# The first layer's attention: score heads of up to 512 keys take the two banks of the score pair in turn

### What does this kernel compute?

```python
u = rms_norm(h, norm_g) @ w_in                       # q, k, v, gate, indexer q/k/w, retention q/k/v/gate
# per block of 128 queries: the indexer scores pick 256 keys, causal by chunks of 64
logits = einsum('bqgrd,bqkgd->bqgrk', q, k_selected) * HEAD_DIM ** -0.5   # 8 heads of 64, 2 key heads
out    = softmax(logits) @ v_selected
h = h + concat([out * silu(a_gate), rms_norm(retention) * silu(r_gate)]) @ w_out
h = h + sigmoid(rms_norm(h) @ ple_gate) * (p @ ple_proj)
```

### What was edited?

Heads of up to 512 keys now alternate: even g uses the pair's left bank, with the semaphore pair 4 as before; odd g uses bank 5, the right one, with the semaphore pair 6. Heads of over 512 keys use both banks as before. A head in the right bank also waits until the newest wide head has been read (there is none during tile 0), and every wide head also waits until the newest right one has. The last bank ring LB, which uses semaphore pair 6 in the tail, starts its count where the right ring ends. `gate_ahead` waits for both rings. The order of instructions on every engine stays as it is, and no instruction that computes or copies is added or taken away.

```diff
-                rS = Ring([PS[:, 2048:3072]], ring_sems[4:5])
+                rS, rN = Ring([PS[:, 2048:3072]], ring_sems[4:5]), Ring(bank[5:6], ring_sems[6:7])
...
-            use = {}
-            in_tail = 0
+            use, beside_of = {}, {}
+            in_tail, newest = 0, {}
             for turn in order:
                 kind = turn[0]
                 if kind == "QK":
                     g = turn[1]
                     for c, (_, w) in enumerate(spans(length(ORDER[work[g][0]]), 1024)):
-                        use["qk", g, c] = rS.next()
+                        narrow = deferred and w <= 512
+                        mine = "right" if narrow and g % 2 else "left"
+                        use["qk", g, c] = (rN if mine == "right" else rS).next()
+                        if deferred:
+                            if mine == "right":
+                                beside_of[g] = newest.get("wide")
+                            elif not narrow:
+                                beside_of[g] = newest.get("right")
+                                newest["wide"] = use["qk", g, c]
+                            newest[mine] = use["qk", g, c]
+                            LB.count = rN.count
...
                             if b.n:
                                 pe.wait_ge(b.freed, b.n)
+                            if beside_of.get(g):
+                                pe.wait_ge(beside_of[g].freed, beside_of[g].n + 1)
...
-                        _, freed = rS.sems[0]
-                        pe.wait_ge(freed, rS.count)
+                        for ring in (rS, rN):
+                            _, freed = ring.sems[0]
+                            pe.wait_ge(freed, ring.count)
```

### What does the profiler show before the change?

How to read it: one execution, slowest core, us unless ns; L and a number is a source line. 1 busy time by engine, 2 the same in 40 slices (tenths; PEclk the granted TensorE clock), 3 DMA queues, 4 the chain that set the end, 5 groups by cost and what they waited for, 6 DMA issues and landing times. The chain is left out here.

```text
span 1065.1 us, 16375 instructions; the slowest of 8 cores (34.1 to 1065.1 us)
## 1 busy us (share of the span) xinstructions
PE 935.5 (88%) x5844; PEld 519.7 (49%) x5844; DVE 732.4 (69%) x1478; ACT 547.9 (51%) x1039; POOL 418.5 (39%) x573
## 2 busy tenths in 40 slices
PE   4869986999999999968999989997999879997975
PEld 3534432444455555544666655543555534443542
DVE  3765877676988887846998886524565757668642
ACT  4735754984133334326667675414334446693641
POOL 1850002531344444333333332102433546888380
PEclk9989998999999999976999999999999999998999
DMA  6522102441000001005333332117343222322120
GB/s 217 166 63 89 60 11 87 141 139 59 12 21 11 20 11 60 1 10 161 103 105 129 125 125 89 61 40 238 135 141 102 72 81 89 129 99 99 59 82 23
DMA packets 52824, 92.27 MB, mean 87 GB/s; under 512 B 8448, under 2 KB 18176, under 8 KB 52736
## 3 DMA queue, kind: packets, MB, share of 16 engines
q1 hardware_dynamic: 52320, 91.06, 26.3%
q10 hardware_dynamic: 416, 0.09, 0.0%
HBM read 74.35 MB, written 16.78 MB: 86 GB/s over the span
## 5 line engine op out<-in xcount | busy, mean ns | idle before, releaser
L381 PE MATMUL PS<-W,H 128*128 128x512 f16 (+1 forms) x2304 | 511.0, 378 | 16.9 <-DVE U L2271 9.4
L381 PEld LDWEIGHTS PS<-W,H 128*128 128x128 f16 x2304 | 224.2, 99 | 260.0 <-DVE U L2271 11.3
L1766 PE MATMUL PS<-W,H 128*128 128x512 f16 x552 | 126.6, 385 | 5.7 <-DVE H L400 3.8
L353 ACT ACTIVATE W<-U,cols 128x512 f16<-128x512 f32 (+1 forms) x168 | 114.2, 708 | 17.3 <-DMA U<-w_chunks 12.7
L367 POOL TENSOR_SCALAR U<-U,cols 128x512 f32<-128x512 f32 (+1 forms) x84 | 74.1, 883 | 116.0 <-ACT W L353 114.4
L369 POOL TENSOR_TENSOR W<-U,W 128x512 f16<-128x512 f32 x88 | 110.4, 1255 | 7.4
L1156 DVE TENSOR_SCALAR_CACHE_REDUCE KIT<-SC,cand,rank 128x384 bf16<-128x384 f32 (+1 forms) x124 | 107.8, 869 | 3.1
L1766 PEld LDWEIGHTS PS<-W,H 128*128 128x128 f16 x552 | 54.1, 99 | 70.3 <-issue 6.6
L360 DVE SCALAR_TENSOR_TENSOR W<-U,cols,W 128x512 f16<-128x512 f32 (+1 forms) x88 | 78.0, 904 | 8.1 <-ACT W L353 7.4
L2979 ACT ACTIVATE U<-PS 128x512 f16<-128x512 f32 (+3 forms) x96 | 46.1, 488 | 53.4 <-PE PS L3147 53.4
L3100 DVE SCALAR_TENSOR_TENSOR U<-PS,U 128x512 f16<-128x512 f32 (+3 forms) x96 | 52.7, 552 | 28.6 <-ACT U L2979 28.2
(11 more groups left out here) (288 smaller groups left out, 1489.3 us busy)
## 6 DMA issues: line engine op xcount, KB each, us to landing
U<-w_chunks SPq DMA_DIRECT2D x176, 256.0 KB, 3.2
U<-x_prompt SPq DMA_DIRECT2D x16, 512.0 KB, 4.3
p_spill<-U SPq DMA_DIRECT2D x8, 512.0 KB, 5.0
h_spill<-U SPq DMA_DIRECT2D x8, 512.0 KB, 2.9
U<-h_spill SPq DMA_DIRECT2D x8, 512.0 KB, 4.8
KIT<-p_spill SPq DMA_DIRECT2D x8, 512.0 KB, 5.7
U<-w_kvi SPq DMA_DIRECT2D x16, 164.0 KB, 4.1
q_spill<-U SPq DMA_DIRECT2D x8, 256.0 KB, 3.3
```

The source lines that it names most:

```text
L353: nc.scalar.activation(hi, stage, ACT.Copy, scale=gain).then_inc(S("whi"), 1)
L381: last = nc.tensor.matmul(b.ap[0:r, 0:w], H16[:, x, k, here], slot[:, y, k, 0:w], start=k == 0 and x + y == 0, stop=k == KT - 1 and x == 1)
L1766: last = nc.tensor.matmul(b.ap, H16[:, x, k, here], slot[:, y, k, :], start=starts and k == ks[0] and x + y == 0, stop=stops and k == ks[- ...
```

### How fast was the old version?

| | |
|---|---|
| median of 3 runs | 1067.87 us (1067.45 to 1067.91) |
| profiled execution | 1066.86 us, of which its span is 1065.1 us |
| core 0 / core 1 / core 5 (next) | 1065.1 / 951.3 / 892.4 us |
| busy on core 0 | PE 935.5, DVE 732.4, ACT 547.9, POOL 418.5 us |
| first layer's attention on core 0 | about 478.7 to 727 us |

### What was predicted before the run?

TensorE's waits before QKs for VectorE's row maximum on core 0 were taken as the bound. Tiles 0, 3, 2 and 1 give 0.8 + 2.0 + 2.1 + 0.5 = 5.4 us, so 1062.5 us; range 1058.5 to 1066.5.

### Did it help?

About level: a run takes 0.49% less time than it did.

| | before | after |
|---|---|---|
| median | 1067.88 us | 1062.31 us |
| ratio of the two | | 0.9951, interval 0.9934 to 0.9968 |
| span of core 0 / core 1 in the profiled execution | 1065.1 / 951.3 us | 1062.1 / 949.6 us |
| attention stage of the first layer: first QK to the start of the next block | 248.68 us | 243.64 us |

A forecast was written before the change was run, and what follows sets the result against it.

The forecast's parts named there:

- The wait that can go is 11.3 us and less than half comes back: TensorE's idle time before narrow heads' QKs, tiles 0 and 3 to 1: 11.3 us is the ceiling, 5.4 us forecast saved.
- The added waits cost nothing: 44 waits added in TensorE's queue before heads are met when reached: cost taken as 0, bound 0.4 us in all.
- Tile 0, 0.8 us: Heads 1 to 7: gain made up to head 3's P, 1.0 us earlier, taken as 0.8 us, between 0.5 and 1.0.
- The clock's reverse: Tile 0: if the clock's rise stays in place while work is 1 us earlier, half of that microsecond is lost.
- The clock stays at one rise: First wide heads after tile 0: the granted clock rises from 0.50 at 498, and the forecast keeps that rise.
- a rise far from 498: Profile after: a clock rise far from 498 was listed as a sign that the prediction is wrong.
- rival 3: After tile 0: denser work makes the clock rise earlier, saving up to 4 us more, 1058.5 us; chance 0.05.
- Tile 3, 2.0 us: Tile 3: out0 starts at 636.45 rather than 638.48, after VectorE's low half of MT; 2.0 of 4.9 us waits gained.
- its inputs come no later, so up to 640.4 its times stay: VectorE in tile 3: gapless from 623.10 with a fixed queue, so its times were to stay unchanged up to 640.4.
- I find no transfer on it that is due at a fixed time: Chain to the block's end at 727: loads are released by what they replace, so the gain stays.
- the predicted 2.1 us: Tile 2: MT is transposed about 1.8 us earlier and out0 starts at 661.5 rather than 663.61, gaining 2.1 us.
- Tile 1, 0.5 us: Tile 1: pp1 still waits for ScalarE's copy of pp0; out0 moves from 686.22 to 685.7, gaining 0.5 us.

The follow-up runs named there:

- kept_busy: Changed kernel plus matmuls whose result nobody reads, in TensorE's idle time of tile 0 and the first wide heads; stage 242.52 us, 0.9951 against the kernel before.
- fewer_waits: Changed kernel without the added waits that an earlier TensorE wait already covers, 2 left of 44; stage 244.91 us, 0.9943 against the kernel before.
- more_waits: Changed kernel with each added wait five times in place of once, 176 more; stage 244.83 us, 0.9916 against the kernel before.

### Why was the prediction right, and where it was not?

- *Only core 0 counts.* Right, 1062.1 against 949.6 us for the next.
- *The wait that can go is 11.3 us and less than half comes back.* Right: the idle time before narrow heads is down to 0.3 us in tile 0 and the load's 1.6 us in tiles 3 to 1, and the stage is 5.04 us shorter, 0.9 us of it by the clock.
- *The added waits cost nothing.* Right as far as it can be told: only in front of QK 8, where TensorE had been idle and the wait was met only just then, do four more of them show, with 0.05 us each.
- *Tile 0, 0.8 us.* Mis-sized, measured 1.44 us up to QK 8. The chain was the right one: P(0) comes 1.48 us after the first QK (1.5 predicted), and TensorE waits 0.37 us for the exponential in later heads as before. But P(3) comes after 3.68 us, not 4.1: the prediction has P(0), P(1) and P(2) some 0.6 us apart, which is ScalarE's exponential and its small second instruction laid end to end (0.40 and 0.19 us), although each starts 0.1 us before the one ahead of it is over; they measure 0.48 and 0.42 us apart. The clock's reverse that had been taken off didn't happen.
- *The clock stays at one rise.* It did not in this profile, and a rise far from 498 was one of the prediction's own signs of being wrong: rival 3 came true for 0.9 us of its 4. kept_busy shows that the mechanism is real and that 1.4 to 2.3 us lie in it.
- *Tile 3, 2.0 us.* The step that failed is "its inputs come no later, so up to 640.4 its times stay". The inputs came earlier, and one of them was a weight piece, which put GpSimd on MIX: 0.68 us. The prediction had read the same collision in the kernel before, tile 1's 1.33 us where tile 2's took 0.69, and used it only in the width of its range. The bound itself, out0 behind VectorE's low half of MT, is right: 21.87 us after the tile's first QK once GpSimd and the load are gone, 21.76 predicted.
- *"I find no transfer on it that is due at a fixed time".* Failed. The queries' load is released by MIX, whose place VectorE fixes, and lands 4 to 5 us later (in tile 3 of after it is issued at 632.99, and TensorE goes on at 637.17). Before, the wait for the maximum covered it, so it had no row of its own. It took 0.3 us in tile 3, beyond GpSimd's part, and 0.5 us in tile 2, where 1.93 of the predicted 2.1 us appear without it.
- *Tile 1, 0.5 us.* Right in size, 0.41: pp1 did wait for ScalarE's copy (0.95 us) and out0 for VectorE (0.69 us). A MIX without GpSimd gives 0.6 us there with or without the change.
- *The rest of the stage carries the gain.* Right, 41.20 us in both.

That the total agrees so closely is luck: errors of +1.5 and -1.9 us, which have nothing to do with each other, cancelled, and in the stages of fewer_waits and more_waits, without the clock's early rise, the gain is 3.8 us and not 5.4. The case weighed against the change in the Trainium skill, "TensorE: Matmul & The Clock Gate", section "HAM oscillation — how this bites in real kernels", where double-buffered PSUM gave no further gain, would have meant 1067.9 us here; in this kernel 4.22 us of 9.2 in tiles 3 to 1 come back once nothing else is in the way.

### What carries over to other kernels?

A wait that is taken away was also the cover of everything released at about the same time: before costing it, list each load that the waiting instruction needs as well, and give its issue and landing a row. An engine whose queue is fixed and whose inputs come earlier can still become slower, if another engine is moved onto one of its instructions, as GpSimd was here; look for the same instruction with two durations, as 0.69 and 1.33 us before the change. And a total that agrees says little: compare stage by stage, and find out first how well a stage repeats, here to 0.03 us where it is as before and to 1.3 us where the banks alternate.

### Unexpected of the hardware

- VectorE and GpSimd at the same time: whoever starts later is longer, GpSimd's subtraction by 0.31 us (1.47 for 1.16), its multiplication L367 behind VectorE's scan (L1188, from 629.73 on in after) by 0.59 us (1.28 for 0.69), VectorE's L1190 by 0.54 us and its L3068 by 0.74 us (1.43 for 0.69). The NORM, a scalar multiplication of 1024 float32 columns, was longer by 0.45 us next to GpSimd too.
- The granted clock rose and fell again within the first wide heads in two of the kernels that alternate in tile 0. With nine matmuls that nobody reads the rise that stays came 9 us after the first QK; without them it came after 16 or 19 us.
- Five semaphore waits in place of one ahead of QK 8, met just as TensorE gets there from idle time, put it off by 0.19 us, about 0.05 us for each of the four; 218 more waits in the whole stage changed its length by less than 0.1 us.
